# State space stage of a hybrid layer: both directions in one GpSimd operation, the skip term on TensorE, the gate product read from PSUM

### What is the reference?

```python
def step(s, inp):                      # one chunk of the scan, in each direction
    q_ch, k_ch, v_ch, a_ch = inp
    y_inter = jnp.einsum('bign,bgrpn->bigrp', q_ch, s) * jnp.exp(a_ch)[..., None]
    to_end = jnp.exp(a_ch[:, -1:] - a_ch)
    s_new = (jnp.exp(a_ch[:, -1])[..., None, None] * s
             + jnp.einsum('bjgn,bjgrp->bgrpn', k_ch, to_end[..., None] * v_ch))
    return s_new, y_inter
...
ys = y_ssd + p['ssd_D'].reshape(SSD_GROUPS, SSD_HPG)[:, :, None] * x_ssd      # the skip term
ys = (ys.reshape(b, L, SSD_INNER) * jax.nn.silu(z)).reshape(b, L, SSD_GROUPS, SSD_NORM_GROUP)
ys = (ys * lax.rsqrt(jnp.mean(ys * ys, axis=-1, keepdims=True) + EPS)).reshape(b, L, SSD_INNER)
```

### What was edited?

The tables `wsc` and `etot` are stored in the order in which each direction walks the chunks, so that one index serves both directions; for that, `stage_p` makes its products `lmm` and `tmm` chunk by chunk (72 products of 32 columns in place of 8 of 288), and multiplies the backward half of `wsc` by `dt` in 18 operations. The two transposed inputs of a step share one tile, and GpSimd makes `xw` and `Sm` of both directions in one operation of 512 columns each, where it made two of 256. The skip term moves from VectorE to TensorE: two diagonal matrices (the rounded weight and its remainder, `Dd`) times the convolved inputs open the accumulation of each pair of chunks in PSUM, in four products of 256 columns. VectorE's two skip operations for each pair fall away, and its gate product reads the sum from PSUM, not from SBUF. A last hunk, not shown, renames a semaphore of the output stage.

```diff
@@ -695,6 +695,10 @@
 
                 return q // 2, (q % 2) * 9
 
+            def walk_tile(d, s):
+
+                return s if d == 0 else ((1, 0)[s] if s < 2 else 19 - s)
+
             def on_sp():
                 sp.dma_start(out=ssdc[:], in_=ssdc_d[:, :]).then_inc(*ct.dma("consts", "tri"))
                 sp.dma_start(out=identf[:], in_=identf_d[:, :]).then_inc(*ct.dma("consts", "idf"))
@@ -712,10 +716,14 @@
                 pe.wait_ge(*ct.at("av", 0))
                 for q in range(4):
                     d, t0 = half_of(q)
-                    pe.matmul(bank(q)[:, 0:288], lhsT=Lm[:, d, :], rhs=av[:, t0:t0 + 9, d * 32:(d + 1) * 32], start=True, stop=True).then_inc(*ct.step("lmm", q))
+                    for s in range(9):
+                        ins = pe.matmul(bank(q)[:, s * 32:(s + 1) * 32], lhsT=Lm[:, d, :], rhs=av[:, walk_tile(d, t0 + s), d * 32:(d + 1) * 32], start=True, stop=True)
+                    ins.then_inc(*ct.step("lmm", q))
                 for q in range(4):
                     d, t0 = half_of(q)
-                    pe.matmul(bank(4 + q)[:, 0:288], lhsT=ones, rhs=av[:, t0:t0 + 9, d * 32:(d + 1) * 32], start=True, stop=True).then_inc(*ct.step("tmm", q))
+                    for s in range(9):
+                        ins = pe.matmul(bank(4 + q)[:, s * 32:(s + 1) * 32], lhsT=ones, rhs=av[:, walk_tile(d, t0 + s), d * 32:(d + 1) * 32], start=True, stop=True)
+                    ins.then_inc(*ct.step("tmm", q))
                 for q in range(4):
                     d, t0 = half_of(q)
                     pe.wait_ge(*ct.at("wexp", q))
@@ -772,7 +780,9 @@
                 dve.wait_ge(*ct.at("av", 0))
                 dve.tensor_scalar(out=nav[:], in0=av[:], scalar1=-1.0, scalar2=None, op0=ALU.mult).then_inc(*ct.step("nav", 0))
                 dve.wait_ge(*ct.at("wexp", 3))
-                dve.tensor_tensor(out=wsc[:], in0=wsc[:], in1=dtv[:].rearrange("p t (d h) -> p d t h", d=2), op=ALU.mult)
+                dve.tensor_tensor(out=wsc[:, 0], in0=wsc[:, 0], in1=dtv[:, :, 0:32], op=ALU.mult)
+                for s in range(18):
+                    dve.tensor_tensor(out=wsc[:, 1, s, :], in0=wsc[:, 1, s, :], in1=dtv[:, walk_tile(1, s), 32:64], op=ALU.mult)
                 dve.wait_ge(*ct.at("xmm", 0))
                 dve.tensor_copy(out=X3[:, 0, :], in_=px).then_inc(*ct.step("xs1", 0))
                 dve.wait_ge(*ct.at("xs1", 0))
@@ -797,7 +807,8 @@
             Sst = [sb("Sst%d" % i, [128, 16, 512], BF16, ph) for i in range(2)]
             S32 = [sb("SS%d" % i, [128, 2, 256], F32, ph) for i in range(2)]
             Sm = sb("Sm", [128, 2, 256], F32, ph)
-            stm = [[sb("stm%d_%d" % (d, i), [128, 2, 384], BF16, ph) for i in range(3)] for d in range(2)]
+            stm = [sb("stm%d" % i, [128, 4, 384], BF16, ph) for i in range(3)]
+            Dd = [sb("Dd%d" % i, [128, 2, 2, 128], BF16, ph) for i in range(2)]
             xw = [sb("xw%d" % i, [128, 2, 256], BF16, ph) for i in range(3)]
             Er = [sb("Er%d" % i, [80, 2, 4, 256], BF16, ph) for i in range(2)]
             El = [sb("El%d" % i, [80, 2, 2, 256], BF16, ph) for i in range(2)]
@@ -840,9 +851,9 @@
                 got += [("z", m, k) for k in range(2) if j == 3 and 0 <= m < 32]
                 return got + ([("s", p)] if p is not None else [])
 
-            def tile_of(d, s):
-
-                return s if d == 0 else ((1, 0)[s] if s < 2 else 19 - s)
+            def place(d, s):
+
+                return d * 2 + (s + d) % 2
 
             items = [x for n in SLOTS for x in blocks_in(n)]
             item_at = {x: i for i, x in enumerate(items)}
@@ -885,7 +896,7 @@
                 def load_cv(p):
                     g, t0 = p // 8, 256 + (p % 8) * 256
                     if p >= 4:
-                        sp.wait_ge(*ct.at("dterm", p - 4))
+                        sp.wait_ge(*ct.at("ymm", 2 * (p - 4) + 1))
                     sp.wait_ge(*ct.landed("cst", 4 * g + 3, 0))
                     sp.wait_ge(*ct.landed("cst", 4 * g + 3, 1))
                     sp.dma_start(out=cvt[p % 4][:], in_=cv_d[g, :, :, t0:t0 + 256].rearrange("k p t -> p k t")).then_inc(*ct.slot("cvl", p % 4, p))
@@ -906,7 +917,7 @@
                         sp.wait_ge(*ct.landed("cst", 4 * g + 2, 1))
                     for d in range(2):
                         pr = j if d == 0 else (0 if j == 0 else 9 - j)
-                        sp.dma_start_transpose(out=stm[d][J % 3][:], in_=cv_d[g, 0:3, :, pr * 256:(pr + 1) * 256].rearrange("k p t -> (k p) t")).then_inc(*ct.slot("stl", J % 3, g, j))
+                        sp.dma_start_transpose(out=stm[J % 3][:, 2 * d:2 * d + 2, :], in_=cv_d[g, 0:3, :, pr * 256:(pr + 1) * 256].rearrange("k p t -> (k p) t")).then_inc(*ct.slot("stl", J % 3, g, j))
 
                 def store_conv(u):
                     g, k = u // 4, u % 4
@@ -964,7 +975,7 @@
                         pe.wait_ge(*ct.at("Sadd", q - 1))
                     J = 9 * g + s // 2
                     for d in range(2):
-                        ins = pe.matmul(bank(5)[:, d * 256:(d + 1) * 256], lhsT=stm[d][J % 3][:, tile_of(d, s) % 2, 256:384], rhs=xw[q % 3][:, d, :], start=True, stop=True)
+                        ins = pe.matmul(bank(5)[:, d * 256:(d + 1) * 256], lhsT=stm[J % 3][:, place(d, s), 256:384], rhs=xw[q % 3][:, d, :], start=True, stop=True)
                     ins.then_inc(*ct.step("Umm", g, s))
 
                 def inter(m):
@@ -991,13 +1002,19 @@
                     if m % 2 == 0:
                         pe.wait_ge(*ct.landed("xsl", m // 2))
                         if m > 0:
-                            pe.wait_ge(*ct.at("dterm", m // 2 - 1))
+                            pe.wait_ge(*ct.at("e2", m // 2 - 1))
+                        if m % 16 == 0:
+                            pe.wait_ge(*ct.at("Dd", m // 16))
+                        for k in range(2):
+                            for part in range(2):
+                                pe.matmul(bank(6)[:, k * 256:(k + 1) * 256], lhsT=Dd[(m // 16) % 2][:, k, part, :], rhs=cvt[(m // 2) % 4][:, k, :],
+                                          start=(k == 0 and part == 0), stop=False, skip_group_check=True)
                     pe.wait_ge(*ct.at("Ms", m))
                     for k in range(2):
                         for rr in range(2):
                             r = 2 * k + rr
                             pe.matmul(bank(6)[rr * 64:(rr + 1) * 64, k * 256 + o:k * 256 + o + 128], lhsT=xst[(m // 2) % 3][:, m % 2, r * 64:(r + 1) * 64],
-                                      rhs=Ms[m % 3][:, r, :], start=True, stop=False, skip_group_check=True)
+                                      rhs=Ms[m % 3][:, r, :], start=False, stop=False, skip_group_check=True)
                         if k == 0:
                             pe.wait_ge(*ct.at("gi", m))
                         for d in range(2):
@@ -1167,21 +1184,24 @@
                         dve.wait_ge(*ct.at("tap", u, h, k - 1))
                         dve.scalar_tensor_tensor(out=acc[h][:, o0:o0 + w], in0=src, scalar=wk, in1=acc[h][:, o0:o0 + w], op0=ALU.mult, op1=ALU.add).then_inc(*ct.step("tap", u, h, k))
 
-                def epilogue(p):
-                    g = p // 8
+                def skip_weights(g):
+                    if g >= 2:
+                        dve.wait_ge(*ct.at("ymm", 16 * (g - 1) - 1))
+                    for k in range(2):
+                        dve.tensor_scalar(out=Dd[g % 2][:, k, 0, :], in0=identb[:], scalar1=vecs[:, V_D + 2 * g + k:V_D + 2 * g + k + 1], scalar2=None, op0=ALU.mult).then_inc(*ct.step("Dhi", g, k))
+                    dve.wait_ge(*ct.at("Dhi", g, 1))
+                    for k in range(2):
+                        ins = dve.scalar_tensor_tensor(out=Dd[g % 2][:, k, 1, :], in0=identb[:], scalar=vecs[:, V_D + 2 * g + k:V_D + 2 * g + k + 1],
+                                                       in1=Dd[g % 2][:, k, 0, :], op0=ALU.mult, op1=ALU.subtract)
+                    ins.then_inc(*ct.step("Dd", g))
+
+                def gate(p):
+                    m = p // 2
                     dve.wait_ge(*ct.at("ymm", 2 * p + 1))
+                    dve.wait_ge(*ct.at("sz", m, 1))
                     if p >= 3:
                         dve.wait_ge(*ct.at("yo", p - 3))
-                    for k in range(2):
-                        ins = dve.scalar_tensor_tensor(out=e2[p % 3][:, k, :], in0=cvt[p % 4][:, k, :], scalar=vecs[:, V_D + 2 * g + k:V_D + 2 * g + k + 1],
-                                                       in1=bank(6)[:, k * 256:(k + 1) * 256], op0=ALU.mult, op1=ALU.add)
-                    ins.then_inc(*ct.step("dterm", p))
-
-                def gate(p):
-                    m = p // 2
-                    dve.wait_ge(*ct.at("dterm", p))
-                    dve.wait_ge(*ct.at("sz", m, 1))
-                    dve.tensor_tensor(out=e2[p % 3][:], in0=e2[p % 3][:], in1=sz[m % 2][:, :, (p % 2) * 256:(p % 2 + 1) * 256], op=ALU.mult).then_inc(*ct.step("e2", p))
```

(26 more changed lines are left out.)

### Where does the old version spend its time?

One profiled execution on the slowest core, in us unless ns is written; L12 is line 12 of the kernel. 1 busy time (PEld: TensorE's weight loads), 2 busy tenths in 40 slices (PEclk: granted clock), 3 DMA queues, 4 the chain that ended last, 5 costly groups with the idle time before them and its releaser, 6 DMA issues.

```text
span 2367.6 us, 33114 instructions; the slowest of 8 cores (2344.4 to 2367.6 us)
## 1 busy us (share of the span) xinstructions
PE 1825.3 (77%) x9288; PEld 912.4 (39%) x9288; DVE 1368.6 (58%) x1684; ACT 926.1 (39%) x1409; POOL 1162.9 (49%) x1139
## 2 busy tenths in 40 slices
PE   7923798897997955667777777777767829999996
PEld 7811343342443442223333333334333414444442
DVE  0063655566456635788989898989896511111112
ACT  0022253342442532345556565656556611122212
POOL 0001334154242310669999989998989610002236
PEclk9856899999998977778988888888877759999999
DMA  4334212123231004574647464555444397245236
GB/s 147 116 116 69 38 36 60 21 48 53 39 60 29 23 24 91 89 95 99 110 90 113 90 108 91 107 96 104 98 102 98 79 117 142 27 120 139 62 90 213
DMA packets 399042, 204.14 MB, mean 86 GB/s; under 512 B 246609, under 2 KB 381777, under 8 KB 398610
## 3 DMA queue, kind: packets, MB, share of 16 engines
q1 hardware_dynamic: 321970, 166.24, 29.0%
q0 software_dynamic: 76896, 35.79, 13.3%
HBM read 142.84 MB, written 45.09 MB: 79 GB/s over the span
## 4 chain that ended last, share of the span: by engine, by line
PE 42%; POOL 19%; DVE 16%; issue 13%; DMA 5%; ACT 2%; SPq 1%; DVEq 1%; POOLq 1%; ACTq 0%
PE ps_all L1371 8%; POOL s_Sm L1248 7%; POOL s_xw L1237 5%; DVE s_acc L1168 5%; PE ps_all L438 5%; PE ps_all L426 4%; PE ps_all L1376 4%; PE ps_all L184 3%; PE ps_all L386 2%; POOL s_Ds L1267 2%; DVE s_Qd L577 2%; PE ps_all L1033 2%; PE ps_all L1026 2%; DVE s_rt L599 1%; DVE s_hT L243 1%
## 5 line engine op out<-in xcount | busy, mean ns | idle before, releaser
L1168 DVE SCALAR_TENSOR_TENSOR s_acc<-s_raw,s_vecs,s_acc 128x1024 f32<-128x1024 f32 (+1 forms) x256 | 446.6, 1745 | 9.0
L1026 PE MATMUL ps_all<-s_hT,s_wc 128*128 128x512 bf16 (+1 forms) x1216 | 309.8, 408 | 59.7 <-DMA s_wc<-w_in 24.2
L1248 POOL TENSOR_TENSOR s_Sm<-s_SS,s_etot 128x256 f32<-128x256 f32 x256 | 273.5, 1087 | 62.4 <-DVE s_SS L1154 41.9
L1237 POOL TENSOR_TENSOR s_xw<-s_stm,s_wsc 128x256 bf16<-128x256 bf16 x272 | 264.5, 994 | 14.3 <-DMA s_stm<-cv_scr 14.3
L1371 PE MATMUL ps_all<-s_yB,s_wA 128*128 128x512 bf16 x1024 | 234.8, 383 | 45.9 <-DMA s_yB<-yr_scr 40.5
L1078 ACT ACTIVATE s_raw<-ps_all 128x512 f32<-128x512 f32 (+1 forms) x152 | 85.3, 563 | 306.9 <-PE ps_all L1026 306.8
L1026 PEld LDWEIGHTS ps_all<-s_hT,s_wc 128*128 128x128 bf16 x1216 | 127.6, 108 | 195.0 <-issue 112.8
L967 PE MATMUL ps_all<-s_xw,s_stm 128*128 128x256 bf16 x272 | 61.7, 315 | 178.4 <-DVE s_SS L1154 106.1
L1267 POOL TENSOR_TENSOR s_Ds<-s_Dec 128x512 f32<-128x512 f32 x128 | 173.9, 1360 | 42.2 <-ACT s_Dec L1061 36.6
L1371 PEld LDWEIGHTS ps_all<-s_yB,s_wA 128*128 128x128 bf16 x1024 | 100.7, 99 | 170.2 <-issue 52.2
L1061 ACT ACTIVATE s_Dec<-ps_all 128x1024 f32<-128x1024 f32 x128 | 131.1, 1024 | 74.7 <-PE ps_all L956 64.3
(11 more groups left out here) (164 smaller groups left out, 3389.7 us busy)
## 6 DMA issues: line engine op xcount, KB each, us to landing
cv_scr<-s_cout SPq DMA_DIRECT2D x64, 256.0 KB, 2.4
s_cvt<-cv_scr SPq DMA_DIRECT2D x64, 256.0 KB, 3.2
s_wst<-w_mod SPq DMA_DIRECT2D x12, 1024.0 KB, 6.5
s_xt<-x SPq DMA_DIRECT2D x16, 512.0 KB, 3.4
s_wr<-w_in POOLq DMA_DIRECT2D x8, 1024.0 KB, 10.1
yr_scr<-s_yg SPq DMA_DIRECT2D x64, 128.0 KB, 1.8
s_wc<-w_in POOLq DMA_DIRECT2D x32, 256.0 KB, 6.7
ysT_scr<-s_yo SPq DMA_DIRECT2D x64, 128.0 KB, 2.1
```

The costliest lines, as they stand in the source:

```text
L1026: ins = pe.matmul(ps[:, 0:w], lhsT=wc[u % 3][:, kc, :], rhs=hT[:, kc, t0:t0 + w], start=(kc == 0), stop=(kc == 7))
L1168: dve.scalar_tensor_tensor(out=acc[h][:, o0:o0 + w], in0=src, scalar=wk, in1=acc[h][:, o0:o0 + w], op0=ALU.mult, op1=ALU.add).then_inc(*ct ...
L1237: ins = pool.tensor_tensor(out=xw[q % 3][:, d, :].rearrange("p (r q) -> p r q", q=64), in0=stm[d][J % 3][:, t % 2, 0:256].rearrange("p (r ...
L1248: ins = pool.tensor_tensor(out=Sm[:, d, :].rearrange("p (r q) -> p r q", q=64), in0=S32[(q - 1) % 2][:, d, :].rearrange("p (r q) -> p r q" ...
```

### How fast was the old version?

| what | value |
|---|---|
| time before, median of 3 runs | 2375.56 us (2375.46 to 2449.34) |
| the profiled execution's own time | 2368.7 us |
| its span on the slowest core | 2367.6 us |
| busy over the span: PE / DVE / ACT / POOL | 1825.3 / 1368.6 / 926.1 / 1162.9 us |
| busy from 1250 to 1800 us (550 us of `stage_s`): PE / DVE / ACT / POOL | 406.77 / 502.92 / 316.02 / 500.43 us |
| granted TensorE clock from 1250 to 1800 us | 0.83 of full speed |
| chunks in these 550 us (decay sums of L1267 on POOL) | 76 |
| busy from 1800 to 1850 us: PE / DVE / POOL | 39.05 / 32.74 / 45.13 us |
| busy from 1850 to 1900 us: PE / DVE / POOL | 44.54 / 29.67 / 25.25 us |

### Faster or slower?

Faster: a run takes 0.55% less time than it did.

The changed kernel takes 2358.26 us (median of 6 runs, 2356.15 to 2365.24) where the kernel before takes 2374.32 us beside it (median of 6): a ratio of 0.9945, with a 95% interval of 0.9927 to 0.9963. By the ratio it is faster by 13 us, by the medians by 16, where the prediction said 28 (2376 to 2348) in its likeliest case.

The account below looks back on a forecast made before the run. GpSimd and VectorE were taken to set the pace together, over a shared way to SBUF; 45 - 8 - 4 = 33 us less, shaded to 28, gave 2348 us, range 2300 to 2385.

Parts of the forecast that it names:

- likeliest case: Whole kernel: 33 us less, shaded to 28 for other waits of the chain, giving 2348 us.
- Three terms of the sum: Whole kernel: 45 us gained under the taps, 8 us lost in the decay stage, 4 us lost in the last 16 chunks.
- The cost of the decay stage: Decay stage: 72 small float32 products for 8 large ones add 8 us, all of it on the path.
- The groups under the taps: The 96 chunks with taps: VectorE loses 0.74 us a chunk, 71 us if it alone sets the pace; 45 taken.
- for certain: VectorE: skip operations go, 0.47 us a chunk, and the gate falls by 0.27 a chunk, both counted as sure gain.
- The prediction's other bound: Chunks with taps: if the shared way to SBUF sets the pace, only the gate's bare 0.7 us a pair leaves, some 34 us.
- GpSimd's merger: GpSimd's decays: one operation of 512 columns takes 1.26 us against 1.18 for the pair, so only waiting is removed.
- The risk that the prediction named: Taps: merged operations make each wait twice as long, VectorE loses its gain, 2390 us; slower given 0.06.
- The last 32 chunks: Last 16 chunks, taken as TensorE's: four more products a pair, 0.1 to 0.15 us each, add some 4 us.

### Why was the prediction wrong on the size?

The change made the kernel faster by 0.55%, 13 us (16 between the medians), as the sum of two parts of opposite sign. With the skip term on TensorE and the gate from PSUM alone, the kernel took 2337.6 us, 37 less than before; GpSimd's merged operations, added to that with the tables that they need, took 21 back, to 2358.3. The main cause is the stage that makes these tables: it lost 26.7 of the 42 us that the groups won. The direction was forecast rightly, the size was not: 28 us were predicted (2376 to 2348), and 2358 lies inside the range. Three terms of the sum were mis-sized, and the errors partly cancel. The direction is in part luck: a gain of 18.9 us in the last 32 chunks, which the prediction had as a small loss, is larger than the whole outcome; without it the stages compared sum to a loss of 3 us.

**The cost of the decay stage: said 8 us, measured 26.7.** This is the largest loss, and the main reason why so little is left of the groups' 42 us. The prediction put 8 us on 64 added float32 products of 32 columns, which is 0.125 us each: less than one weight load of 264 ns in the row that it went by, and a product has two. They take 0.43: two passes, each with its own load of 128 x 128 weights, while the granted clock is at 0.50 from the first to the last. The stage's two sums (`lmm` and `tmm`) went from 4.2 and 2.8 us to 15.5 each, and nothing hid it: the stage's later products and its split come behind them, and the next stage's first copy comes 17 us behind the split in both kernels. With wide products put back and the same tables, the stage took 34.6 us as before the change, and the kernel 2325 and 2331 us in two runs.

**The groups under the taps: said 45 us for 96 chunks, measured 21.** What VectorE was to lose came out as said: skip and gate fell from 52.0 to 16.3 us in 48 chunks, 0.74 us a chunk as predicted. The wrong step was to count this as a gain "for certain". 0.43 of it is work (the two skip operations). The other 0.31 was the gate's waiting: 1303 ns under load, where the same operation takes 678 from PSUM, and 0.68 us from SBUF when nothing is in its way. That wait wasn't removed; the next operation that needs the way into SBUF that VectorE shares with GpSimd took it over. The taps and the new diagonal matrices rose by 0.60 us a chunk, more than the gate gave up, and the pace improved by 0.18 (2.9 us in a group of 16). Over all cores, in chunks 16 to 80, with the shortest durations of each kind of operation taken as bare, VectorE's bare time fell from 6.01 to 5.61 us a chunk and its waits inside operations rose from 1.40 to 1.63. One first tap, 0.88 us when free, took 5.96 us behind GpSimd's descriptor write and four operations in a row. That the wait belongs to the place, not to the operation, was shown in three ways: with GpSimd's operations left as before, the taps and matrices rose as well, to 226.1 us in 48 chunks from 204.2; with the matrices made ahead of time, the taps and matrices together took 230.4 us in place of 233.0 and the groups stayed at 116.0; and a first tap with two sources waited as long as the one with one source (0.56 and 0.59 us a chunk).

The Trainium skill has a rule for this on the page "SBUF — State Buffer", section "SBUF: two separate sides": VectorE (with two SBUF inputs, or in a mode that uses both ports) and GpSimd share a pair of ports under an exclusive lock, held for a whole instruction. The trace agrees on who waits: operations that read PSUM stay at 678 ns here, and a sum with one SBUF input, put in place of a tap, stays at 1345, while taps of 1.27 us bare take 1.68. In this case's timeline one VectorE operation waited through four GpSimd operations, not one; why it isn't let in between them is left open.

The prediction's other bound, 34 us if the shared way sets the pace, was nearer than the 45 taken, but sharing isn't the whole limit either. With the last of five taps left out and an operation of about the same length that needs no shared way in its place, a group fell from 116 to 112.3 us, a third of what was taken off the shared way. What holds the rest wasn't settled.

**GpSimd's merger: said to remove waiting, not work.** Alone, a pair of 256-column decays takes 1.18 us and one of 512 takes 1.04 (the prediction borrowed 1.26 from an addition of another form), so there is a little work saved, 0.14 us. Under the taps it brought nothing to the groups beside the other part: 116.0 us without the merger, 116.0 to 116.5 with it. Where the taps are over it brought some 5 us. So the merger itself is a small gain, and its tables are the loss: with wide products the whole change takes 2325 and 2331 us, less than the 2337.6 of skip and gate alone. The risk that the prediction named, that merged operations make VectorE wait longer, is real: with the merger and without the rest, a group took 123.5 us against 119.4 and the kernel 2408.6 us; the gate from SBUF then took 1926 ns. It did not decide here; that the gate's move to PSUM is the reason is argued from that row, not shown.

**The last 32 chunks: said 4 us slower, measured 18.9 faster.** The prediction took the last 16 for TensorE's, added its four new products a pair, and booked nothing for the 16 before. In medians over the cores, which don't add up exactly, the 16 before won 8.5 us (85.7 to 77.2) and the last 16 won 8.6 (63.7 to 55.1). The windows view of the last 16 chunks, before and after (busy us of PE, PEld, DVE, ACT, POOL; PEclk):

```profile
1843.00:1900.00 57.00, 49.25 (x313) 25.90 (x310) 36.02 (x57) 40.12 (x54) 30.35 (x25) 0.80 0.28 67
```

```profile
1832.00:1883.00 51.00, 46.94 (x345) 27.54 (x343) 26.16 (x41) 40.34 (x55) 29.41 (x25) 0.93 0.31 77
```

With 32 more matmuls TensorE is busy for 2.3 us less: the new products were busy for 5.3 us, but the granted clock is 0.93 and not 0.80, and TensorE's idle time falls from 7.8 to 4.1 us. Most of the gain is that of skip and gate: with that part alone, the time from chunk 96 to the last gate was 137.6 us against 151.2, and 132.3 with the merger too; with the merger alone it was 149.8. The clock goes the same way: in the last 16 chunks it was 0.79 before, 0.88 with skip and gate alone and 0.73 with the merger alone (medians over the cores). Why it rose stays open; of TensorE's 7.8 us of idle time before, 2.3 ended with VectorE and 5.0 with ScalarE.

### What carries over to other kernels?

Split an operation's time under load into its bare time and its wait before booking it as a gain: the bare time leaves with the operation, the wait goes to the next one in line for the same resource, and waits can grow on top: here 0.40 us a chunk less of VectorE's own work gave 0.18 of pace. Price every helper a change needs (here a table's order) by its own passes, weight loads and granted clock, and look for a form that keeps the wide operation; here 18 small copies were worth 27 us. And a change of several parts wants its parts measured alone: one part won 37 us, the other cost 21, and that one only through the form of its tables.

### What did the runs show of the hardware?

- A VectorE operation that needs the way into SBUF shared with GpSimd can wait through a whole run of GpSimd operations: 5.96 us for a tap of 0.88, with one descriptor write and four operations in that time, none of them delayed.
- One GpSimd multiply of 512 columns takes 1.04 us alone, less than two of 256 (1.18) and less than an addition of 512 columns (1.27).
- Float32 products of 32 columns, each made in two passes with a load of 128 x 128 weights, took 0.43 us; they kept TensorE busy for 30.4 of 31 us, and the granted clock stayed at 0.50 throughout.
